# A two-layer hybrid decoder on one core: moving a projection half, the sample keys, y's low parts and output columns in the mixer's written-out order

### What does this kernel compute?

```python
for l in range(DEPTH):                                   # DEPTH = 2
    proj = x @ w_in[l]                                   # 1024 -> 3584 columns
    xa, ga, qb, fb, vb, gb, qc, kc, vc, gc = split(proj)
    ya = rglru(xa, ga);  yb = hgrn2(qb, fb, vb, gb);  yc = retention(qc, kc, vc, gc)
    y_mix = concat([ya, yb, yc]) @ w_out[l]              # 1024 -> 1024
    x = layernorm(ALPHA * x + y_mix)
    x = layernorm(ALPHA * x + moe(x))                    # 16 experts, two per token
```

```python
scores = (q @ k.T) * decay;  o = scores @ v + (q * q_dec) @ S
S_new = g**L * S + (k * k_dec).T @ v
mu = o.mean(-1);  var = ((o - mu)**2).mean(-1)
y = (o - mu) * rsqrt(var + eps) * silu(gc)
```

### Which lines change?

Three places in TensorE's order, one in ScalarE's and one in VectorE's, in each of the two layers. No instruction is added or removed; two projection calls and one output product are divided, and one wait for `y_low` and one for PSUM pairs stand elsewhere.

- TensorE: the first half of kc1 stands ahead of `sample_states(0, 0)`, with the `take` of its two pairs; the second half of gc1 stands ahead of `sample_keys`; of `w_out_columns(1, 0)` the first two row slices stay ahead of the average of the output and the last two go behind it, and `w_out_columns(0, 1, range(0, 2))` goes behind the average of the square.
- ScalarE: `keys(1, 1)` stands ahead of `sample_keys(1, 0)`.
- VectorE: `sample_states_done(1, 2)` is called behind the second of the three low parts of y, no longer ahead of the first.

```diff
@@ TensorE @@
                 chunk_states(0, 2)
+                kc = take(2, 2)
+                project_half(kc, 0, False)
                 sample_states(0, 0)
-                project(2)
+                project_half(kc, 1, False)
                 b = take(0, 2)
                 retained(0, b, b + 2)
                 project(2)
@@
                 project_half(gc, 0, False)
                 scores(1, 0)
                 turn_keys(1)
+                project_half(gc, 1, False)
                 b = take(0, 1)
                 sample_keys(b)
-                project_half(gc, 1, False)
                 chunk_states(1, 1)
                 sample_states(1, 2)
@@
                 retained(1, b, 5)
-                w_out_columns(1, 0)
+                w_out_columns(1, 0, range(0, 2))
                 b = take(3, 1)
                 pe.wait_ge(s["co_sb"], l * 2 + 2)
                 average_packed(c_o[1], b, 16, "cmean_ps")
-                pe.wait_ge(s["y_low"], l * 5 + 3)
-                w_out_columns(0, 1, range(0, 2))
+                w_out_columns(1, 0, range(2, 4))
                 b = take(3, 1)
                 pe.wait_ge(s["csq_sb"], l * 2 + 2)
                 average_packed(c_sq[1], b, 32, "cvar_ps")
+                pe.wait_ge(s["y_low"], l * 5 + 3)
+                w_out_columns(0, 1, range(0, 2))
                 w_out_columns(1, 1, range(0, 2))
                 pe.wait_ge(s["y_low"], l * 5 + 5)
                 w_out_columns(0, 1, range(2, 4))
@@ ScalarE @@
                 mixer_highs(14)
+                keys(1, 1)
                 sample_keys(1, 0)
                 free(act, 0, 1)
-                keys(1, 1)
                 act.wait_ge(s["y_c"], l * 4 + 2)
                 projected(13)
@@ VectorE @@
                 scores_done(1, 0)
                 states_done(1, 1)
-                sample_states_done(1, 2)
                 for k in range(0, KC - 2, 2):
                     dve.wait_ge(s["y_high"], l * 5 + k // 2 + 1)
                     TT(ysT[:, 1, k:k + 2, :], y32[:, k:k + 2, :], ysT[:, 0, k:k + 2, :].bitcast(f32), ALU.subtract)\
                         .then_inc(s["y_low"], 1)
+                    if k == 2:
+                        sample_states_done(1, 2)
                 mixer_lows(15)
```

### Where does the old version spend its time?

One profiled execution on the slowest core, in us unless ns is written; L12 is line 12 of the kernel. 1 busy time (PEld: TensorE's weight loads), 2 busy tenths in 40 slices (PEclk: granted clock), 3 DMA queues, 4 the chain that ended last, 5 costly groups with the idle time before them and its releaser, 6 DMA issues.

```text
span 1504.4 us, 23232 instructions
## 1 busy us (share of the span) xinstructions
PE 1263.0 (84%) x8184; PEld 1113.6 (74%) x8184; DVE 1004.0 (67%) x1284; ACT 805.6 (54%) x875; POOL 172.9 (11%) x176
## 2 busy tenths in 40 slices
PE   6999999887199999999169999998853999999960
PEld 6999898787187777777169998988852877777750
DVE  3598534256288888887755984342662888888958
ACT  3544424133078888886326444241323888888851
POOL 5012322000600000000200122210002000000011
PEclk8999989798599999999579999997976999999985
DMA  9535321141679999997502223211416999999933
GB/s 267 194 113 154 102 88 57 60 168 42 216 285 389 388 386 399 387 387 295 183 24 63 74 83 101 88 57 60 168 56 229 375 391 388 392 389 388 400 125 137
DMA packets 124525, 321.52 MB, mean 214 GB/s; under 512 B 12058, under 2 KB 57824, under 8 KB 124320
## 3 DMA queue, kind: packets, MB, share of 16 engines
q1 hardware_dynamic: 102288, 248.02, 44.9%
q10 hardware_dynamic: 11728, 42.11, 7.6%
q0 software_dynamic: 10432, 30.36, 6.0%
HBM read 278.17 MB, written 42.31 MB: 213 GB/s over the span
## 4 chain that ended last, share of the span: by engine, by line
PE 51%; DVE 17%; issue 13%; ACT 9%; DVEq 4%; DMA 3%; ACTq 2%; POOL 1%; POOLq 0%; SPq 0%
PE ps L631 15%; PE ps L1058 9%; PE ps L897 7%; DVE ws L1960 5%; PE ps L1035 5%; PE ps L639 4%; ACT ws L1375 3%; DVE ws_more L1960 2%; PE ps L682 2%; DVEq L2086 1%; PE ps L1017 1%; PE ps L820 1%; DMA xd<-x,di 1%; POOL xd L563 1%; ACT L1446 1%
## 5 line engine op out<-in xcount | busy, mean ns | idle before, releaser
L631 PE MATMUL ps<-xsT,ws 128*128 128x260 f32 x2112 | 272.9, 293 | 7.6 <-DVE ws L1556 4.0
L631 PEld LDWEIGHTS ps<-xsT,ws 128*128 128x128 f32 x2112 | 268.3, 198 | 12.9 <-issue 7.3
L1035 PE MATMUL ps<-ws,XeT 128*128 128x512 f32 x1152 | 276.6, 396 | 0.7 <-DVE XeT L2096 0.7
L1035 PEld LDWEIGHTS ps<-ws,XeT 128*128 128x128 f32 x1152 | 215.7, 190 | 46.7 <-issue 1.1
L1960 DVE TENSOR_TENSOR ws<-raw,ws 128x1024 fp32r<-128x1024 f32 x128 | 152.4, 1221 | 14.6 <-ACT ws L1375 13.4
L1577 DVE TENSOR_TENSOR ws<-raw,ws 128x1024 fp32r<-128x1024 f32 x64 | 89.2, 1431 | 87.9 <-ACT ws L1121 86.4
L897 PE MATMUL ps<-ws,xsT 128*128 128x256 f32 (+1 forms) x960 | 128.6, 299 | 16.2 <-DVE xsT L1888 10.8
L1375 ACT ACTIVATE ws<-raw 128x1024 fp32r<-128x1024 f32 x128 | 129.7, 1056 | 22.2 <-PE ps L1058 15.6
L897 PEld LDWEIGHTS ps<-ws,xsT 128*128 128x128 f32 (+1 forms) x960 | 119.8, 186 | 23.4 <-issue 12.5
L1960 DVE TENSOR_TENSOR ws<-raw_a,ws 128x1024 fp32r<-128x1024 f32 x96 | 112.0, 1220 | 3.2 <-ACT ws L1375 3.1
L1375 ACT ACTIVATE ws<-raw_a 128x1024 fp32r<-128x1024 f32 x96 | 98.7, 1058 | 13.1 <-PE ps L1035 13.1
(11 more groups left out here) (365 smaller groups left out, 1818.5 us busy)
## 6 DMA issues: line engine op xcount, KB each, us to landing
raw<-in_exp_w_up SPq DMA_DIRECT2D x96, 512.0 KB, 8.4
raw<-in_exp_w_gate SPq DMA_DIRECT2D x64, 512.0 KB, 8.3
raw<-in_w_in SPq DMA_DIRECT2D x56, 512.0 KB, 5.7
raw_b<-in_exp_w_gate SPq DMA_DIRECT2D x48, 512.0 KB, 8.6
raw_a<-in_exp_w_down SPq DMA_DIRECT2D x48, 512.0 KB, 5.1
raw_b<-in_exp_w_down SPq DMA_DIRECT2D x48, 512.0 KB, 7.9
raw_a<-in_exp_w_up SPq DMA_DIRECT2D x32, 512.0 KB, 8.4
raw<-in_exp_w_down SPq DMA_DIRECT2D x32, 512.0 KB, 8.4
```

The source lines that it names most:

```text
L631: op = nc.tensor.matmul(ps[:, b + 2 * c + th, 0:HALF], w[a][:, k, c * P:(c + 1) * P], xsT[:, bb, 4 * half + k, th * HALF:(th + 1) * HALF], ...
L1035: op = nc.tensor.matmul(ps[:, 2 * e + m, :], XeT[:, bb, e, 2 * q + kk, :], w[a][:, kk, :], start=q + kk + i3 == 0, stop=q == 3 and kk == 1 ...
```

### How fast was the old version?

| | |
|---|---|
| median of three executions | 1502.07 us |
| lowest, highest | 1498.11, 1502.30 us |
| profiled execution: its own time | 1506.27 us |
| its span, first to last instruction | 1504.4 us |
| mean granted TensorE clock | 0.904 of full speed |
| TensorE busy | 1263.0 us (84%) |
| VectorE busy | 1004.0 us (67%) |
| ScalarE busy | 805.6 us (54%) |
| GpSimd busy | 172.9 us (11%) |

### What was expected?

TensorE was taken as the path, losing time to idle and low clock. Layers of -12.1 and -9.4 sum to -21.5 us: 1506.27 becomes 1484.8, or 1480.6 on the median's footing; range 1474 to 1490.

### Faster or slower?

Faster: a run takes 1.6% less time than it did.

The changed kernel took 1479.08 us (median of four executions, 1474.04 to 1482.48), the kernel before, measured beside it, 1502.18. The ratio is 0.9842, with a 95% interval of 0.9823 to 0.9861: 23.7 us less, 20.9 to 26.6. The forecast was 1480.6. The profiled execution took 1479.72 us with a span of 1477.9, against 1506.27 and 1504.4; for its own time the forecast was 1484.8.

A forecast was written before the change was run, and what follows sets the result against it.

The forecast's parts named there:

- Part 1: kc1's first half ahead of the first sample states: idle 1.35 us in place of 0.61; +0.74 per layer.
- Part 2: gc1's second half ahead of the sample keys: sample states 9.35 us after the transposes, against 12.41; -3.06 per layer.
- Part 3: VectorE's order: output product starts 4.7 us after the sample states' start, against 9.09; -4.4 per layer.
- Part 4: Output columns reordered: idle of 2.68 us goes, -2.7 per layer, and -2.7 more in the first layer for low clock.
- What follows the mixer: First turned tile, router, scatter and expert phase: not shortened, but moves along, so the mixer's gain reaches the end.
- (a): Low clock comes back elsewhere, in both layers: costs 9.1 us of the gain, time 1489.7; chance 0.15.
- (b): Low stretches around kc1 and in the output product go altogether: 10.6 us more gained, 1470; chance 0.06.
- (c): ScalarE's and VectorE's chain to y's last lows bounds the reordered output columns: -16.8 us, time 1485.3; chance 0.10.
- (d): Bursts never reach 2.4 GHz in kc1's halves and first output product: +24.2 us against -21.5, time 1504.8; chance 0.03.

The follow-up runs named there:

- mid_keys: Changed kernel with sample keys inside gc1's second half, and the first output product's first two row slices waiting only for y's first low; 1482.81 us, ratio 0.986.
- the new tile order: Changed kernel with the third output tile ahead of the first turned tile and each later tile one place earlier; 1474.70 us, ratio 0.9808.
- all three orders: Changed kernel with output tiles one place earlier, sample keys inside gc1's second half and the first output product's wait cut; 1471.39 us, ratio 0.9793.

### Why was the prediction right, and where not?

**Part 1.** Forecast +0.74 per layer: the idle is 1.35 and 1.34, as forecast to 0.01. The low clock was taken as 3.1 us as before. Stretch a shows about 1.7 in the first layer and 0.1 in the second, but there b is 1.6 longer than in the first: low clock that had moved behind `retained`. Up to the end of the last transpose (a and b on equal footing) each layer became 0.6 to 0.7 us shorter, where 0.74 more was forecast. In the traces with part 1, a goes from 16.7 to 19.9, so this term is chance and its bounds (-3.1 to +2.4) were the honest statement. The cover was right: VectorE's update ended at 201.55 and POOL's stores delayed nothing.

**Part 2.** Forecast 9.35 from the last transpose to the sample states, measured 9.44 in both layers (9.19 from the end of the last transpose), and the same in every trace that had part 2 with the swap and without the cuts of mid_keys; idle forecast 1.5, measured 1.46. The swap was costed at nothing because its copy lay under the projection; leaving it out costs 11 us in all, where the wait alone gives 3.

**Part 3.** Forecast 4.7 from the sample states to the product, measured 4.33, with a wait of 0.36 and 0.66 for the lows, where 0.7 at most was forecast. I had added 0.35 for a slower run of the sample states, of which 0.3 came in the first layer and nothing in the second; the lows set the start. The product was 9.71 and 8.48 against 9.4.

**Part 4.** Forecast no idle with 0.4 us of cover. The last low ended 0.4 before TensorE needed it, and ScalarE's second high stood where the working had it. The idle of 2.68 and, in the first layer, the low stretch behind it are gone, as forecast. One term was missed: in the second layer `retained` and the 30 products ran at full clock, f 10.21, where I had kept the clock of before. That is 3.1 us that no step named.

**What follows the mixer** moved with it: outside the two stretches the spans differ by 2.9 us, within the 1206.6 to 1214.7 seen in traces of kernels without the new tile order, which are alike there.

**The sum.** -12.1 and -9.4 were forecast for the layers of the profiled execution, -14.0 and -15.4 measured in them (table A), with 2.9 given back outside: 26.5 us less, where 21.5 were forecast. Between the medians it is 23.1, by the ratio 23.7. By waits alone, with the 1.5 behind the idle of 2.1, the change is worth some 19.5 us; the two measurements of 23.7 and 22.7 hold some 3 to 4 more. So the waits were forecast to 0.4 us and the clock was not, and that the forecast came within 1.5 us of the median, 1479.08, is partly luck. I counted 2.7 in the first layer for a low stretch that comes in some executions, and nothing for the low stretches that the new order avoids in `retained` of some layers, nor for the clock outside the mixers. The second of these made the forecast gain too small, the other two too large.

**The rivals.** (a), low clock coming back, did not take the gain of this kernel, but it was nearer than the working has it. Its argument against was that an idle of 2.44 brought none; in the changed kernel's traces that idle was followed by low clock in three layers of four. It is also what took the gain of mid_keys. (b) came in part: the second layer ran its `retained` and stretch a at full clock, but had 1.6 us of low clock more in b, and its first output product took 8.48 where full clock gives 7.2. (c) came within 0.4 us. (d) fell: kc1's first half ran in 5.98 to 6.00 us, at full clock and right behind an idle of 1.35, in both layers of all seven traces that have part 1; at the low clock it would have taken 11.6. The Trainium skill, page "TensorE: Matmul & The Clock Gate", section "HAM oscillation — how this bites in real kernels", tells of bursts of products that each last less than the wait ahead of them and each start at the low clock. Here the wait is 1.35 us with over 15 us of work behind it, and the half right behind it ran at full clock, so the prediction took that rule too far. The 7.55 of the second half, behind the eight-row products, shows the low clock in part of it.

### What carries over to other kernels?

Where one engine is the path and its lists are written by hand, walk its waits in order of time, set the end of the last work to zero, and add up the releasing chain on each side: the terms of the waits came out within 0.1 to 0.4 us here. Then move work that is ready under the wait, and look on the releasing engine for what stands ahead of the releasing instruction but isn't needed for it. Price the swap that makes room on the second engine as well: without it half of this change is lost. Here a last 1.2 us of wait per layer gave nothing that could be measured, because the chance of the clock was larger.

### What did the runs show of the hardware that was not expected?

The granted clock makes equal work unequal in one execution. `retained` with 30 column products took 10.2 us (clock 1.00), 11.8 (0.86) or 13.3 (0.74), in kernels whose orders are equal there. Products with only 8 rows keep TensorE busy, but the clock fell during or behind them in most layers, and where it fell early they took up to 7.19 us in place of 3.67.

An idle of 2.1 us (L777) was followed by 1.2 GHz in nine of ten layers, one of 2.68 in six of twelve, and one of 2.44 (ahead of the first turned tile) in thirteen of twenty-four, within 1.4 us of its end. Right behind the idle of 1.35 the clock was full in all fourteen layers. What stood ahead of these idles differs, so the figures don't show that the length of the idle decides.

The executions of one kernel spread over up to 15 us (1466.65 to 1481.87 with all three orders, 1474.0 to 1487.7 for the changed one), which is as much as two of the four parts are worth; a single profiled execution can't rank them.
